# Modulation tiles of the first stage on ScalarE's DMA queue, weight tiles on SyncE's

### What is the reference?

```python
mod = silu(c) @ w_ada + b_ada                    # w_ada (2048, 6144)
shift, scale, gate = split(mod, 3)
u = x * (1 + scale) + shift                      # x (1024, 2048)
h = u @ w_in                                     # w_in (2048, 8704)
p_in, p_gate, q, k, v, a_gate, g_merge = split(h)
y_pool = pool_mixer(p_in) * silu(p_gate)
y_attn = sliding_window_attention(q, k, v, sinks) * silu(a_gate)
g_pool, g_attn = split(sigmoid(g_merge), 2)
merged = g_pool * (y_pool @ w_pool_up) + g_attn * (y_attn @ w_attn_up)
out = layernorm(ALPHA * x + gate * (merged @ w_out))
```

### Which lines change?

The 32 modulation tiles of the first stage leave SyncE's list and are issued by ScalarE: those of steps 0 to 2 between the first and the second chunk of x, those of step k + 3 after the high part of u of step k. Waits on the slots are the same; the place in the ring is the same. The 16 modulation tiles of the gate stay with SyncE.

```diff
             for n, tile in enumerate(STREAM):
+                if tile[0] == "mod" and tile[1] < 2 * NK:
+                    continue
                 if n >= RAW:
...
         def _(act):
+            def load_mods(k):
+
+                for m in (2 * k, 2 * k + 1):
+                    n = SLOT_OF["mod", m]
+                    if n >= RAW:
+                        last = STREAM[n - RAW]
+                        act.wait_ge(mod_made if last[0] == "mod" else w_used, last[1] + 1)
+                    act.dma_start(raw[:, n % RAW], w_mod[m]).then_inc(landed[n % RAW], 16)
+
             act.dma_start(x_chunk[:, 0:4], xt[:, 0:4]).then_inc(x_landed[0], 16)
+            load_mods(0)
+            load_mods(1)
+            load_mods(2)
             for n in range(1, 4):
                 act.dma_start(x_chunk[:, 4 * n:4 * n + 4], xt[:, 4 * n:4 * n + 4]).then_inc(x_landed[n], 16)
...
                 nc.scalar.copy(u_own[:, 0, k], u_full[:, k, T:]).then_inc(u_hi, 1)
+                if k + 3 < NK:
+                    load_mods(k + 3)
```

### Where does the old version spend its time?

The page is one execution under the profiler, slowest core; times in us unless marked ns, Lnnn a source line. Parts: engine busy times, 40 slices in busy tenths (PEclk is TensorE's granted clock), DMA queues, the critical chain, the costliest instruction groups (busy, mean ns, idle before and its releaser), DMA issues.

```text
span 505.6 us, 4079 instructions; the slowest of 8 cores (501.2 to 505.6 us)
## 1 busy us (share of the span) xinstructions
PE 415.9 (82%) x1564; PEld 272.3 (54%) x1564; DVE 336.6 (67%) x325; ACT 188.4 (37%) x197; POOL 11.8 (2%) x11
## 2 busy tenths in 40 slices
PE   4277866697879779897999888988499999999990
PEld 3133322232233224685777677766387888767660
DVE  1455265444625641885999887788869789887966
ACT  3100000000000003662675753556556877666530
POOL 0000000000000000000000000000311100000000
PEclk9688897786778678788799989998889999999996
DMA  8999999999999999999999999999979999999922
GB/s 217 346 342 338 338 338 333 332 340 335 326 354 338 330 332 334 340 327 342 328 340 325 347 336 341 331 336 345 324 252 292 336 338 339 334 331 337 315 100 83
DMA packets 24786, 160.42 MB, mean 317 GB/s; under 512 B 3008, under 2 KB 3136, under 8 KB 6464
## 3 DMA queue, kind: packets, MB, share of 16 engines
q1 hardware_dynamic: 23760, 157.42, 93.2%
q10 hardware_dynamic: 1008, 2.76, 2.0%
HBM read 159.12 MB, written 1.05 MB: 317 GB/s over the span
## 4 chain that ended last, share of the span: by engine, by line
DMA 47%; PE 40%; DVE 7%; ACT 3%; POOL 1%; SPq 0%; issue 0%; DVEq 0%; ACTq 0%
DMA raw<-w_in 33%; PE ps L732 8%; DMA raw<-w_out 7%; PE ps L733 7%; PE ps L734 7%; DMA raw<-w_mod 7%; PE ps L773 6%; PE ps L785 5%; DVE lo L522 4%; ACT hi L366 3%; PE ps L737 2%; DVE raw L513 1%; PE ps L946 1%; PE ps L775 1%; PE ps L778 1%; POOL arena L327 1%
## 5 line engine op out<-in xcount | busy, mean ns | idle before, releaser
L522 DVE TENSOR_TENSOR lo<-raw,hi 128x2048 fp32r<-128x2048 f32 (+2 forms) x80 | 170.9, 2145 | 57.9 <-ACT hi L366 57.5
L366 ACT CAST hi<-raw 128x2048 fp32r<-128x2048 f32 (+2 forms) x80 | 141.9, 1780 | 113.9 <-DMA raw<-w_in 73.7
L513 DVE CUSTOM_DVE_ANT_0 raw<-raw,c,columns_sb 128x2048 f32<-128x2048 f32 x48 | 112.8, 2349 | 92.2 <-DMA raw<-w_mod 92.2
L773 PE MATMUL ps<-raw,x_in 128*128 128x512 f32 x128 | 83.8, 816 | 44.1 <-DMA raw<-w_in 44.1
L732 PE MATMUL ps<-hi,u_own 128*128 128x512 f32 x232 | 99.6, 429 | 19.2 <-DVE lo L522 18.5
L733 PE MATMUL ps<-lo,u_own 128*128 128x512 f32 x232 | 95.4, 411 | 0.0
L734 PE MATMUL ps<-hi,u_own 128*128 128x512 f32 x232 | 94.9, 409 | 0.0
L773 PEld LDWEIGHTS ps<-raw,x_in 128*128 128x128 f32 x128 | 31.9, 260 | 89.3 <-DMA raw<-w_in 51.8
L732 PEld LDWEIGHTS ps<-hi,u_own 128*128 128x128 f32 x232 | 46.6, 201 | 38.4 <-DVE lo L522 16.2
L384 ACT CAST u_own<-x_in 128x128 fp32r<-128x128 f32 x16 | 4.8, 298 | 141.1 <-DVE x_in L539 141.1
L734 PEld LDWEIGHTS ps<-hi,u_own 128*128 128x128 f32 x232 | 46.7, 201 | 10.3
(11 more groups left out here) (90 smaller groups left out, 231.3 us busy)
## 6 DMA issues: line engine op xcount, KB each, us to landing
raw<-w_in SPq DMA_DIRECT2D x68, 1024.0 KB, 17.7
raw<-w_mod SPq DMA_DIRECT2D x48, 1024.0 KB, 19.6
raw<-w_up SPq DMA_DIRECT2D x16, 1024.0 KB, 16.4
raw<-w_out SPq DMA_DIRECT2D x10, 1024.0 KB, 18.3
raw<-w_out SPq DMA_DIRECT2D x8, 512.0 KB, 17.8
x_in<-xt ACTq DMA_DIRECT2D x4, 512.0 KB, 10.2
raw<-w_out SPq DMA_DIRECT2D x8, 256.0 KB, 14.4
arena<-w_grp SPq DMA_DIRECT2D x1, 1024.0 KB, 15.0
```

The lines of the kernel that those rows point to most:

```text
L366: nc.scalar.copy(hi[:, m % HI, cols], raw[:, s, cols]).then_inc(w_hi, 1)
L513: nc.vector.tensor_tensor_reduce(out=tile, in0=tile, in1=c2[:], scale=0.5, scalar=bias[:, n:n + 1], op0=ALU.mult, op1=ALU.add, accum_out=m ...
L522: nc.vector.tensor_tensor(lo[:, s, cols], raw[:, s, cols], hi[:, m % HI, cols].bitcast(F32), ALU.subtract).then_inc(w_lo, 1)
L773: nc.tensor.matmul(ps[:, bank], u_full[:, k, T:], raw[:, s, n * NB:(n + 1) * NB], start=k == 0, stop=k == NK - 1)
```

### What were the times without the change?

| | us |
|---|---|
| median of 3 runs | 508.07 (507.28 to 520.32) |
| profiled execution, its own time | 507.38 |
| its span on the slowest core (5) | 505.6 |
| TensorE matmul busy | 415.9 (82%) |
| VectorE busy | 336.6 (67%) |
| ScalarE busy | 188.4 (37%) |

### What was predicted before the run?

The prediction took the first stage to be bound by DMA transfers. It summed 508.1 us before, 0 for the start and 2 us for DMA engines running dry to 510 us, range 505 to 520.

### Faster or slower?

The edit cost 1.4% of the run time.

| | before | after |
|---|---|---|
| median of 5 runs each, us | 508.32 | 513.74 |
| range, us | 507.28 to 520.32 | 512.45 to 519.3 |
| ratio after / before | | 1.014 (95%: 1.0103 to 1.0176) |
| profiled execution, its own time, us | 507.38 | 519.3 |
| its span on the slowest core, us | 505.6 (core 5) | 517.5 (core 4) |

The change costs 1.4%, some 5.4 us by the medians. The profiled execution after is the longest of its five, and its 12 us must not be read as the cost of the change: its cores 4 and 5 alone ran at a mean granted clock of 0.78 to 0.88 from 300 to 480 us, where the other four executions had no such core (means over the whole execution of 0.909 to 0.925 on all eight). Stretches are therefore compared on core 0, whose mean clock is alike in both (0.920 before, 0.917 after). Single instructions of the first stage, which lies ahead of 300 us, are shown on core 4.

A forecast was written before the change was run, and what follows sets the result against it.

The forecast's parts named there:

- transfers bound the stage: First stage: the 16 DMA engines are 1.00 busy at 333 to 340 GB/s from 20 us, so two queues only reorder tiles.
- a gain would need idle DMA engines: First stage: outside the first 10 us (0.77 busy) no DMA is idle; faster by over 2% got chance 0.03.
- priced the start at nothing: Start: six tile issues cost ScalarE about 3.3 us, c comes near 15 us; 0 to 1 us on VectorE, summed as 0.
- a backlog of over 10 MB hides the rest: Start: the 0 to 1 us that VectorE may lose to a later c is hidden behind queued transfers.
- three x chunks behind six tiles come about level: Start: 10.5 MB at 335 GB/s takes 31 to 33 us; the second chunk is wanted for matmuls begun at 33.23 us.
- a slot held early is a smaller buffer: Steady state of the first stage: weight tiles arrive earlier than needed and modulation tiles later, as the queues share the engines.
- the DMA engines run dry rarely, 2 us in all: Steady state: expected loss from DMA engines without work, 2 us, the only nonzero term added to 508.1 us.
- TensorE has only 6.5 us in 40 to spare: First stage: TensorE works 33.45 of 40 us, so it has little slack when tiles come late.
- ScalarE now waits in its program: First-stage steps: ScalarE waits for the previous weight tile before making the next high part, tying VectorE closer to TensorE; no size.
- The rival: First stage: late modulation tiles leave TensorE waiting and slots unreleased, 1 us per step of sixteen, 524 us; slower had chance 0.17.

### Why was the prediction right in direction and too small?

The forecast was 510 us, 2 us slower, in a range of 505 to 520; measured were 513.74 us against 508.32, 5.4 us slower (1.4%, 1.03 to 1.76%).

**The main cause.** ScalarE's queue and SyncE's share the DMA engines, so the weight tiles, alone on SyncE's, run ahead of the modulation tiles that are needed first. In list order modulation tiles were 32 of the 56 tiles of the stage (57%); beside a loaded second queue they got about half: at the end of the stage the modulation columns (VectorE makes one from each modulation tile) came 6.4 to 6.6 us apart on core 4, where one tile takes 3.1 us at 338 GB/s, and the last began at 197.34 us, where it had been 181.90. The weight tiles of the last four steps, landed early, sat 16.1 us on average in their ring slots, which TensorE could not release, where it had been 7.3 us. So nothing could be issued into these slots and the DMA engines ran dry: 292 GB/s from 200 to 240 us on core 0, where there had been 338. With only the tiles of steps 3 to 15 on ScalarE's queue the kernel lost 0.87% and had this hole; with steps 0 to 12 on it and the last six tiles back in SyncE's list the hole was gone (share 1.00) and the loss 0.63%, with an early hole left. That ScalarE's waits are not the cause was measured: with the waits kept and all tiles in one queue the ratio was 1.0004 (0.9985 to 1.0022).

**The forecast said that transfers bound the stage, that no byte or slot changes, and that a gain would need idle DMA engines, of which there were none.** Held. The share had been 1.00 at 333 to 340 GB/s, no experiment was faster than the kernel before, and the loss shows as megabytes not moved (3.8 MB on core 0 in three stretches of 40 us).

**It priced the start at nothing: six tile issues cost 3.3 us, so c (the vector that VectorE multiplies with every modulation tile) is ready near 15 us, as needed, and a backlog of over 10 MB hides the rest.** The step that failed. The six did take 3.86 us on core 4, but the issues of the constants behind them held ScalarE 4.58, 5.64 and 2.95 us, and c's last copy began at 26.50 us. The first column started at 27.11 us instead of 13.83 on that core, where c had been what released it before the change as well. Pricing an issue by the three that went into an almost empty queue (1.67 us) was the error. That a backlog hides a late c held: the sixth column began at 40.65 us, before at 41.10, and with ScalarE's six early tiles alone the start was as late and the cost 0.22%. What the forecast left out stands behind it: the seventh tile, issued into ScalarE's queue at 32.33 us behind three x chunks and three constants, landed only at 61.22 us, and VectorE waited 17.69 us for it; issued at 32.40 us into SyncE's queue, with only the six early tiles on ScalarE's, it landed at 44.14. From 40 to 80 us the DMA share fell to 0.91 on core 0. With the late start and steps 3 to 12 on ScalarE the kernel lost 0.63%, while steps 3 to 12 alone lost 0.08%.

**It held that three x chunks behind six tiles come about level.** Held in the change: the second chunk landed at 36.37 us on core 4, and TensorE first used it at 38.93 us, behind other matmuls.

**It held that in the steady state a slot held early is a smaller buffer, and that the DMA engines run dry rarely, 2 us in all.** The mechanism was right, the size of this term was not. With this term alone, steps 3 to 15, the median was 4.3 us above the kernel before (514.09 against 509.76); the whole change measures 5.4 us, on another chip. What was missed is where it is charged: not evenly but at the stage's end, where SyncE already sends tiles of the next stage. The row behind "TensorE has only 6.5 us in 40 to spare" was also of a core at a granted clock of 0.79; core 0, at 0.88, worked 30.33 us of the same 40.

**It held that ScalarE now waits in its program, which ties VectorE closer to TensorE.** True as a description, and it gave no price; the waits alone cost nothing that shows (1.0004, as above).

**The rival: 524 us, by 1 us per step of sixteen.** Right in kind (late modulation tiles, idle TensorE, unreleased slots), about a third of its price. The steps do not add up: tiles of steps 3 to 12 alone cost 0.08%, of steps 13 to 15 alone 0.06%, both within their intervals of nothing, and together 0.87%, measured on another chip. Weight tiles that ran ahead cost nothing as long as a stretch in list order followed.

In "DMA: Bandwidth & Descriptors", section "Queues, rings and completion order", the Trainium skill says that each DMA engine takes turns between the queues that have work for it, a packet at a time. The trace agrees as far as it can: with both queues loaded, tiles of one came 6.4 to 6.6 us apart, about twice 3.1. On the same page, under "Issuing engines are not separate DMA queues", the Trainium skill says that several issuing engines save only the time of issuing. Here not even that was saved: ScalarE spent 13.2 us in three issues.

Left open: with c made ahead of the later issues the first column began at 11.81 us, but the kernel took 517.85 us against 509.76 (1.59%), no less than the change. TensorE waited 15.77 us for a chunk of x there, the DMA engines were busy (0.99) from 40 to 80 us on core 4 and then ran dry the more from 200 to 240 us (0.85), so this way of filling the early hole gained nothing. A lower clock does not explain it, as three of its four executions had no core below 0.841 and took 517.43 to 518.05 us; what the wait for x costs was not measured by itself. Open too is the exact share of the two holes in the 5.4 us, as the parts were measured on other chips than the whole.

### What carries over to other kernels?

When one ring is fed in the order of use and the DMA engines are already full, as here, a second queue adds no bandwidth; it only gives up the order, and the tiles needed first pay. Tiles that run ahead can cost nothing until a stretch comes that needs the slots, so test parts together and not only one at a time, and look for the bill at the end of the stage. Ask also what already stands in the second queue: here the first tile of the loop waited behind x and constants. On an engine that also computes, put its small early work ahead of a long run of issues, but count what then lands late.

### What did the runs show of the hardware?

- An issue on ScalarE's queue took 0.4 to 0.8 us for the first ten in the changed kernel, and 4.58, 5.64 and 2.95 us for the three small ones behind these ten, six of which were 1 MB tiles. With six tiles, four x chunks and two constants ahead, the next took 5.62 us though c's work lay between them. ScalarE did nothing else meanwhile.
- 14 us of late start in a stage with DMA engines 1.00 busy were made up by the sixth column (41.51 us against 41.10), and the kernel that had only this late start lost 0.22%.
- Two loaded queues moved as much as one: 342 to 345 GB/s from 40 to 120 us with steps 3 to 15 on ScalarE's queue, 344 and 345 GB/s with the waits alone.
- At a lower granted clock TensorE takes over as the limit in the last stage. From 420 to 480 us core 0 had 0.81 with steps 0 to 2 on ScalarE's queue, TensorE was busy all 60 us and the DMA share was 0.87; in the kernel before, on another chip, it was 1.00, 59.23 us and 0.99.
